# Moving the convolution's squares, sums and roots among the attention heads of the first block

## The edit

The squares of the convolution's first three tiles are made one by one at steps 4, 7 and 9, each in a quarter of the buffer of its own, where before all were made at step 10 in two quarters. The square of the fourth tile (VectorE) moves from step 10 to step 9; its sum stays at step 11. Both square roots move from step 13 to step 15, behind the last exponential, with the scaling of the convolution behind them, and the attention gain of the first half moves from step 14 to step 19. The extra square root that loaded the table at step 17 is left out.

```diff
-    norms = {9: [("conv", 3, p) for p in range(3)], 10: [("cn", 0)], 11: [("cn", 1)], 12: [("an", 0, 0)],
-             13: [("an", 0, 1), ("roots",)], 14: [("an", 0, 2), ("cn", 2, 0)], 15: [("cn", 2, 1), ("cn", 2, 2)],
-             16: [("cn", 2, 3)], 17: [("table",), ("cn", 2, 4)]}
+    norms = {4: [("csq", 0)], 7: [("csq", 1)], 9: [("conv", 3, p) for p in range(3)] + [("csq", 2), ("cn", 0)], 11: [("cn", 1)],
+             12: [("an", 0, 0)], 13: [("an", 0, 1)], 15: [("roots",)], 16: [("cn", 2, 0)], 17: [("cn", 2, 1), ("cn", 2, 2)],
+             18: [("cn", 2, 3)], 19: [("cn", 2, 4), ("an", 0, 2)]}
...
-                    total(("rms", "c"), 256, "ones", sq(0, 1), po.at("sq", "c", 2), sq(1, 2), dv.at("sqlast", "c"))
+                    total(("rms", "c"), 256, "ones", sq(0, 1), po.at("sq", "c", 2), sq(3, 4), dv.at("sqlast", "c"))
...
-                elif s[0] == "cn" and s[1] == 0:
-                    for j in range(3):
-                        q.wait_ge(*dv.at("conv", j))
-                        if j > 1:
-                            q.wait_ge(*po.at("sq", "c", j - 1))
-                        e.activation(sq(0, 1) if j == 0 else sq(1, 2), cs[:, j, :], ACT.Square).then_inc(*ac.to("sq", "c", j))
+                elif s[0] == "csq":
+                    j = s[1]
+                    q.wait_ge(*dv.at("conv", j))
+                    e.activation(sq(j, j + 1), cs[:, j, :], ACT.Square).then_inc(*ac.to("sq", "c", j))
                 elif s[0] == "roots":
                     root(("c",), R(0, 1))
                     root(("a", 0), hs[:, 122:123])
-                elif s[0] == "table":
-                    e.activation(hs[:, 126:127], hs[:, 122:123], ACT.Sqrt).then_inc(*ac.to("table"))
...
                 elif s[0] == "cn" and s[1] == 0:
-                    q.wait_ge(*po.at("sq", "c", 2))
-                    last_square("c", cs[:, 3, :], sq(1, 2), dv.at("conv", 3))
+                    last_square("c", cs[:, 3, :], sq(3, 4), dv.at("conv", 3))
...
-            add_squares("c", 3, sq(0, 1), lambda k: sq(1, 2))
+            add_squares("c", 3, sq(0, 1), lambda k: sq(k, k + 1))
```

## The computation

```python
def rmsnorm(x, g):
    y = x32 * lax.rsqrt(jnp.mean(x32 * x32, axis=-1, keepdims=True) + EPS)
    return (y * g.astype(jnp.float32)).astype(x.dtype)
...
    a = latent_attention(apply_rope(q, cos, sin), apply_rope(k, cos, sin), v, kc, vc)
    sc = gb * short_conv3(gc * u, conv_w[l])
    mix = jnp.concatenate([rmsnorm(a, attn_out_norm[l]), rmsnorm(sc, conv_out_norm[l])], axis=-1)
    x = x + m[:, :, 5] * (mix @ w_mix_out[l])
```

## Baseline

| what | before |
|---|---|
| median of 3 runs | 1592.58 us (1592.13 to 1593.59) |
| profiled execution, its own time | 1591.74 us |
| its span | 1590.0 us |
| PE busy | 1421.8 us (89%) |
| DVE busy | 1129.3 us (71%) |
| ACT busy | 619.7 us (39%) |
| POOL busy | 411.2 us (26%) |
| PE busy, 503.1 to 513.0 us, granted clock | 6.55 of 9.90 us, 0.66 |
| PE busy, 513.0 to 519.4 us, granted clock | 5.94 of 6.40 us, 1.00 |
| PE busy, 519.4 to 526.6 us, granted clock | 4.81 of 7.20 us, 1.00 |
| PE busy, 526.6 to 537.0 us, granted clock | 10.40 of 10.40 us, 0.84 |

### Profiler output for the unedited kernel

How to read it: one execution, slowest core, us unless ns; L and a number is a source line. 1 busy time by engine, 2 the same in 40 slices (tenths; PEclk the granted TensorE clock), 3 DMA queues, 4 the chain that set the end, 5 groups by cost and what they waited for, 6 DMA issues and landing times.

```text
span 1590.0 us, 19541 instructions
## 1 busy us (share of the span) xinstructions
PE 1421.8 (89%) x7157; PEld 1059.9 (67%) x7157; DVE 1129.3 (71%) x2289; ACT 619.7 (39%) x1347; POOL 411.2 (26%) x391
## 2 busy tenths in 40 slices
PE   6899999999999999999999998888888777777777
PEld 6788888889887899999899995333333333333322
DVE  5877675556875687777898779667777676677744
ACT  2422222223555644445556654333333333333322
POOL 2000010001200100011007225544455444444440
PEclk9799999999999999999999999999999999998999
DMA  9654586445642365565444679999999999999996
GB/s 371 223 164 143 154 283 211 153 148 156 225 135 79 93 192 183 177 179 177 154 139 151 199 303 394 421 422 421 421 422 421 421 422 420 421 421 422 422 421 283
DMA packets 86335, 435.94 MB, mean 274 GB/s; under 512 B 9504, under 2 KB 13728, under 8 KB 53216
## 3 DMA queue, kind: packets, MB, share of 16 engines
q0 software_dynamic: 45024, 298.08, 46.6%
q1 hardware_dynamic: 41216, 136.62, 26.4%
HBM read 433.61 MB, written 1.05 MB: 273 GB/s over the span
## 4 chain that ended last, share of the span: by engine, by line
PE 61%; DVE 16%; DMA 15%; ACT 4%; issue 1%; POOL 1%; SPq 0%; ACTq 0%; DVEq 0%; POOLq 0%
PE ps L546 15%; PE ps L548 15%; PE ps L547 15%; PE ps L927 13%; DMA HF<-in_puv,AB 8%; DMA WF<-in_puv,AB 4%; DMA work<-in_puv,AB 2%; DVE WR L1311 2%; DVE work L2134 1%; DMA ring<-in_w_adaT 1%; DVE HF L2134 1%; ACT L1286 1%; DVE ring L2134 1%; ACT WR L947 1%; ACT AB L1290 0%
## 5 line engine op out<-in xcount | busy, mean ns | idle before, releaser
L546 PE MATMUL ps<-HR,WR 128*128 128x256 f32 (+2 forms) x1224 | 389.3, 318 | 8.7 <-DVE WR L1311 7.1
L547 PE MATMUL ps<-HR,WR 128*128 128x256 f32 (+2 forms) x1224 | 384.9, 314 | 0.0
L548 PE MATMUL ps<-HR,WR 128*128 128x256 f32 (+2 forms) x1224 | 384.9, 314 | 0.0
L1311 DVE TENSOR_TENSOR WR<-ring,WR 128x1024 fp32r<-128x1024 f32 (+1 forms) x245 | 285.5, 1173 | 119.8 <-ACT WR L947 118.7
L947 ACT CAST WR<-ring 128x1024 fp32r<-128x1024 f32 (+1 forms) x245 | 241.7, 993 | 299.3 <-PE ps L548 299.1
L546 PEld LDWEIGHTS ps<-HR,WR 128*128 128x128 f32 x1224 | 234.4, 191 | 25.5 <-issue 6.8
L547 PEld LDWEIGHTS ps<-HR,WR 128*128 128x128 f32 x1224 | 234.4, 192 | 14.1 <-issue 0.2
L548 PEld LDWEIGHTS ps<-HR,WR 128*128 128x128 f32 x1224 | 234.2, 191 | 14.1
L546 PE MATMUL ps<-AR,WR 128*128 128x256 f32 (+1 forms) x535 | 165.4, 309 | 0.9 <-DVE AF L1704 0.9
L547 PE MATMUL ps<-AR,WR 128*128 128x256 f32 (+1 forms) x535 | 164.9, 308 | 0.0
L548 PE MATMUL ps<-AR,WR 128*128 128x256 f32 (+1 forms) x535 | 164.9, 308 | 0.0
(11 more groups left out here) (325 smaller groups left out, 2272.2 us busy)
## 6 DMA issues: line engine op xcount, KB each, us to landing
AB<-in_w_adaT POOLq DMA_DIRECT2D x56, 512.0 KB, 4.4
ring<-in_f1i SPq DMA_DIRECT2D x44, 512.0 KB, 4.4
ring<-in_f2i SPq DMA_DIRECT2D x44, 512.0 KB, 3.5
ring<-in_w SPq DMA_DIRECT2D x29, 512.0 KB, 3.6
ring<-in_f1o SPq DMA_DIRECT2D x21, 512.0 KB, 3.7
ring<-in_f2o SPq DMA_DIRECT2D x16, 512.0 KB, 3.9
ring<-in_wq SPq DMA_DIRECT2D x16, 512.0 KB, 4.3
ring<-in_mi SPq DMA_DIRECT2D x12, 512.0 KB, 4.3
```

Source lines behind the costliest of these rows:

```text
L546: e.matmul(o, l[0], r[0], start=first, stop=False)
L547: e.matmul(o, l[0], r[1], start=False, stop=False)
L548: return e.matmul(o, l[1], r[0], start=False, stop=last)
L1311: e.tensor_tensor(WS[:, m % NSP, 1, 0:nk * cols], ring[:, (NA + m) % NS, 0:nk * cols], WS[:, m % NSP, 0, 0:nk * cols].bitcast(F32), ALU.su ...
```

## Timing with the edit

Change in run time: -0.32%.

| | before | after |
|---|---|---|
| median | 1592.36 us (8 runs, 1589.27 to 1593.59) | 1586.15 us (8 runs, 1585.31 to 1588.12) |
| profiled execution, its own time | 1591.74 us | 1586.0 us |
| its span | 1590.0 us | 1584.3 us |

The ratio of before and after is 0.9968, with a 95% interval of 0.9958 to 0.9979: 3.3 to 6.7 us faster, 5.1 us in the middle, where the medians lie 6.2 us apart. The kernel after, run again on another occasion beside the experiments, took 1587.03 us against 1592.64 us, ratio 0.9966 [0.9952, 0.9979]. Of 44 executions of the kernel before, 14 took 1589.0 to 1590.4 us and 30 took 1591.5 to 1595.4 us, and all three that were traced (1591.74, 1592.91 and 1591.77 us) are of the longer kind.

The account below looks back on a forecast made before the run. No engine is full; work put between two pairs of heads on the ring of engines delays the next pair. Terms -4.4 - 2.2 + 2.3 = -4.3 us, passed on by later stages, gave 1588.4 us, range 1586.0 to 1591.0.

Parts of the forecast that it names:

- the addition of the parts: Whole change: -4.4 us ahead of head 12, -2.2 us from the table loads, +2.3 us in the tail, sum -4.3 us.
- The gap ahead of head 12: Between heads 10 and 12: the convolution's sums start 3.35 us sooner, at full clock; head 12 gains about 4.4 us.
- The table loads between heads 13 and 14: The roots' two loads hold back head 14's exponential after its maximum is ready; without them it gains 2.2 us.
- The tail: Last exponential to end of second half's division: 5.6 us before, estimated 7.9 us after, VectorE last, 2.3 us lost.
- The size of the whole: Whole kernel: 4.3 us faster, 1588.4 us, passed on by later stages; chances 0.66 faster, 0.28 within 0.2%, 0.06 slower.
- The strongest way to be slower: VectorE's longer tail idles TensorE, output projection wholly at low clock, copies wait for scaling: about 1596 us; slower chance 0.06.

## Looking back

### Why the prediction was right in its sum, and which of its steps were not

The main cause of the measured gain is that the sums of the convolution's squares no longer wait between two pairs of attention heads. Before, TensorE stood idle 3.35 us for GpSimd's last addition and made the sums at a granted clock of 0.50; from the exponential of head 10 to that of head 12 it took 9.96 us, and with the change 4.65. Take as the stage the time from the mixer's first exponential to the first table load of the second feed-forward: 101.50 us before, 97.42 us after. With TensorE kept busy by extra matmuls in all kernels, so that its clock stayed full in the stage, this part of the change alone shortened the stage from 99.12 to 95.51 us, and the whole change to 95.34 us. Without the extra matmuls neither part alone did that: the stage took 100.98 us with the squares alone moved and 101.45 us with the roots alone, for the reason given under the addition of the parts.

- **The gap ahead of head 12, forecast 4.4 us (the sums 3.35 us sooner and at full clock in half the time): right, and for its reason.** Counted from the first exponential, the sums start 3.50 us sooner (45.89 us before, 42.39 after), take 1.08 us where they took 2.08, and head 12's exponential comes 4.49 us sooner (50.99 and 46.50 us). The forecast left out that head 10 itself comes 0.81 us later: from head 8's exponential to head 10's it takes 7.75 us, before 6.94. Head 12 doesn't pay for that, as neither the sums nor the reciprocal waited for head 10; the step between the two shrank by so much more, 5.31 us. Two things make head 10 later in the trace. The fourth square (0.42 us on VectorE) now precedes head 10's maximum. And the convolution's two multiply-adds took 1.35 us together, where they take 1.00 us with GpSimd idle: in the traces with early squares GpSimd's addition (0.85 us, 0.72 in the kernel before) runs across them. The Trainium skill's page "SBUF — State Buffer", section "SBUF: two separate sides", says that GpSimd and VectorE share one pair of ports as an exclusive lock, and that VectorE instructions with two operands in SBUF ask for it beside a GpSimd instruction that reads SBUF. Both multiply-adds have two such operands and GpSimd's addition reads SBUF, and the trace agrees, with 0.35 us.

- **The table loads between heads 13 and 14, forecast 2.2 us: right.** The step from head 12 to head 14 went from 6.37 to 3.96 us, 2.41 us; with the roots alone moved it went to 4.14 us. The Trainium skill's page "ScalarE: Activation LUTs", section "What ACT_TABLE_LOAD costs", gives about 1283 ns for one load; the trace agrees with 1.28 us, for each of the loads.

- **The tail, from the end of the last exponential to the end of the second half's division, forecast to grow by 2.3 us to 7.9 us with VectorE last: right in size, and half right in its reason.** It took 8.29 us in one trace and 7.78 us in another. In the second VectorE was last: the scaling, the splitting and the first half's gain, all behind the late root. In the first TensorE was last by 0.55 us, since its clock had fallen to half at 514.4 us and the last products took 5.22 us. Without the two late roots, and so without a load there, the tail took 6.37 us and the kernel 1584.49 us, 2.5 us less than the kernel after beside it. So moving the roots buys nothing by order alone: moved alone, they left the time where it was (1592.22 us, ratio 0.9998 [0.9989, 1.0007]).

- **The addition of the parts: the step that failed.** The forecast took the squares as 4.4 us and the roots as about nothing (-2.2 + 2.3), and priced the clock in the squares' gap alone, as a gain of about 1 us; half clock behind that gap it put at nothing. By that the squares alone should have given nearly all; moved alone, they gave 2.2 us by the medians (1590.46 us) and 1.4 us by the ratio (0.9991 [0.9982, 1.0]). In their trace TensorE waited 2.80 us for head 14 behind the table loads, its clock fell to half for 13.7 us, the tail took 9.25 us and the stage 100.98 us, only 0.5 us less than before. With TensorE kept busy the same order took a tail of 5.59 us and a stage of 95.51 us, as good as the 95.34 us of the whole change kept busy (1586.41 us in all for both). So the spell at half clock, not the order, had taken the gain. With the roots moved as well the spells were 10.2 and 6.8 us in two traces, the stage 97.42 and 97.45 us. Measured against the same order kept busy, half clock cost the stage 2.4 us before, 5.5 us with the squares alone moved and 2.1 us after: in the whole change the clock gave back 0.3 us, and not 1. That the shorter wait ahead of head 14 is what makes the spells shorter fits the traces but was not tried by itself. The Trainium skill's page "TensorE: Matmul & The Clock Gate", section "What's actually happening", says that "the default state is throttled, and activity releases the throttle"; the runs with extra matmuls agree: no spell in this stage in any of the three, where every other trace has one or two.

- **The size of the whole, forecast 4.3 us (1588.4 us; 1592.58 less 4.3 is 1588.3), measured 6.2 us by the medians (1586.15 us) and 5.1 us by the ratio (0.9968).** The stage gives 101.50 - 97.42 = 4.08 us, near the forecast. Of the 5.7 us between the spans of the two traces 1.37 us more lie ahead of everything that the change touches, and 0.3 us behind the stage: in three of three traces of before the clock fell at about 448 us, behind a wait of TensorE for VectorE's rotations, and the first exponential came at 461.9 to 462.3 us; in two of two of after it didn't fall, behind the same wait of 1.47 us, and the first exponential came at 460.6 to 460.7 us. The change isn't its cause in any way that the runs show: the kernel before with extra matmuls, all of them later than this place, didn't have the spell, and the kernel after with them did. So what was measured beyond the forecast is no merit of the change that the runs show. Why the clock fell there in the traces of before, and what the shorter executions of before do otherwise, stays open.

- **The strongest way to be slower** was the output projection at half clock throughout. It ran at half clock for 3.6 and 4.9 us in the two traces of after, and for 3.4 us before, so this cost hardly changed.

### What to carry to other kernels

Where a chain of small steps goes round several engines, take the work that doesn't belong to the chain out of the gap between two rounds and do it early, in buffers of its own; the gain is the wait that ended last there, less what the early work delays in its new place where the chain waits for that (here a head came 0.81 us later, and the next pair of heads lost nothing by it). Where such a chain runs through TensorE, price each wait twice: by its length, and by the half clock that may follow it, since a part of a change can lose its gain to a spell that the other part would have avoided. A cheap trial is to put matmuls that nobody reads into the waits: if two orders then take the same time, it was the clock that told them apart.

### What the runs showed of the hardware that was not expected

- Extra matmuls made a kernel faster: with eleven of them, 128x256 in fp32, in waits of the kernel before its stage took 99.12 us in place of 101.50, and the kernel 1588.21 us in place of 1592.3 (ratio 0.9976 [0.9966, 0.9986]). What the medians show beyond 2.4 us isn't theirs by these traces: 1.5 us lie ahead of the first of them.
- The granted clock of the same code fell at 518.5 us in one execution and at 514.4 us in another, and ahead of the heads it fell in some executions and not in others, so one trace's spells aren't those of every run; the stage took 97.42 and 97.45 us all the same.
- Two multiply-adds on VectorE went from 1.00 to 1.35 us when a GpSimd addition of 0.72 us, itself stretched to 0.85 us, fell across them. An addition of the same size that began 0.36 us behind a VectorE addition of 1.23 us took 1.46 us, and VectorE's kept its 1.23 us.
